# A decoder layer on one core: the first weight chunk loaded ahead of the small vectors and split in halves around the last token tile, and GpSimd's b1 split behind the second chunk's

## The chip, the core and the metric

One NeuronCore of a Trainium2 chip runs the whole layer as one program. The metric is the device time of one execution in microseconds. TensorE (PE) multiplies, VectorE (DVE), ScalarE (ACT) and GpSimd (POOL) do the work between, and SyncE (SP) issues most of the loads.

## What is computed

One decoder layer on 512 tokens of width 1024, in float32. Cut to what matters:

```
h = rms_norm(x, norm1_g)
z = h @ w_in                          # 1024 x 2560: xr, gr, q, k, v
xr = causal_depthwise_conv(xr, conv_w, conv_b)
y_rnn = rg_lru(xr, ...) * gelu(gr)    # gates from xr, then a scan over the tokens
y_attn = differential attention of q, k, v
x = x + concat(y_rnn, y_attn) @ w_out
x = x + moe_ffn(rms_norm(x), router_w, router_b, w1, b1, w2, b2)   # top 4 of 32 experts
```

## The kernel before

Each engine has its own instruction list, written out by hand, and runs it in order; semaphores tie the lists together. There is no scheduler: an instruction that waits holds up all that stand behind it on its engine.

Float32 products are made of two parts. A weight chunk (128 x 2048 elements, 1 MB) is loaded to raw. ScalarE rounds it to hi (hi_part, L717), VectorE makes lo = raw - hi (lo_part, L1007), and TensorE runs three matmuls for each product (three_passes, L364 to L366): hi by hi, lo by hi, hi by lo. The activations are split in the same way into ht_hi and ht_lo. w_in is ten such chunks, w_out four; chunk n goes to raw slot n mod 6.

The start of the program goes as follows. SP issues the four token tiles of x, norm1's gain behind the first, nine small loads into vec_rows (L450 to L458: convolution, biases, lambda, norm gains, router bias), then chunk 0, four loads of the lambda vectors (L469), and the other chunks. For each token tile t, ScalarE makes the root mean square (L741, L721, L722), VectorE scales the tile to xs (L1022), and TensorE transposes it in two groups of four (L1385) into banks of acc, group 2t + g in bank (2t + g) mod 7. ScalarE copies each group to ht_hi (L734), and VectorE makes ht_lo (L1014). Ahead of the last tile's ht pieces, both engines split chunk 0; behind them, chunk 1. TensorE then transposes the small vectors (L1389) once all nine have landed.

TensorE's projection is a list of steps, z_step(s), of 24 matmuls each with 512 columns (for k in 8: three passes). Steps 0 and 1 use chunk 0, steps 2 and 3 chunk 1. Step 0 waits for lo of chunk 0 and for all eight pieces of ht_lo. Behind step 1 stands lru_gate(0) (L1418, L1419), which needs the convolved first block, conv(0) (L1074, L1076).

On VectorE, conv(0) stands behind the setup chain: the transposed vectors are copied to vec (L1032), and some 25 operations on 1 to 8 elements in each partition (L1035 to L1062) make the constants, each one waiting for the one before. The chain also needs the lambda loads (L1038).

GpSimd loads four block-diagonal pieces, router_w and b1 at the start, makes constants, and then splits b1 into three bf16 parts (CAST L562, store L563, TENSOR_TENSOR L565). Behind this come the MEMSETs of route and item_off (L568 to L575) and, after the three stores, that of qm (L578).

Of the kernel before, what the change touches and what calls it, by code (L numbers as in the profile page):

```python
# [23 lines left out]
F32 = mybir.dt.float32  # L24
# [8 lines left out]
P = 128  # L33
RAW = 6
# [18 lines left out]
def layer_kernel(nc, x, norm1_g, w_in, conv_w, conv_b, lru_wa, lru_ba, lru_wx, lru_bx, lru_lambda,  # L53
# [25 lines left out]
    with ctx:  # L79
# [3 lines left out]
        def sem(name):  # L83
            return ctx.enter_context(nc.semaphore(name))
# [160 lines left out]
        x_loaded = [sem(f"x_loaded{n}") for n in range(NT)]  # L245
        gain_loaded = sem("gain_loaded")
        lo_vec = sem("lo_vec")
        raw_loaded = [sem(f"raw_loaded{n}") for n in range(RING)]
        y_stored = sem("y_stored")
        sums_stored = sem("sums_stored")  # L250
# [95 lines left out]
        def pre_chunk(n):  # L346
            return n, n % RAW, n % HI, 16 * (n // RAW + 1)
# [20 lines left out]
        def columns(t, k=KD):  # L368
            return t[:].rearrange("p (k n) -> p k n", k=k)
# [57 lines left out]
        def load_n_items(eng):  # L427
            eng.wait_ge(tables_ready, 1)
            return eng.value_load(item_e[0:1, ITEMS + 1:ITEMS + 2], min_val=E, max_val=ITEMS - 1)

        SS, RS, TMP, SOFT, LAM = 0, 4, 8, 12, 56
        SUMS, NMAX, INV = 36, 40, 44

# [6 lines left out]

        @block.sync
        def _(sp):
            for t in range(NT):
                sp.dma_start(xres[:, t, :], x[0, P * t:P * t + P, :]).then_inc(x_loaded[t], 16)
                if t == 0:
                    sp.dma_start(gain[:], norm1_g.broadcast_to([P, D])).then_inc(gain_loaded, 16)


            sp.wait_ge(vec_zero, 1)
            sp.dma_start(vec_rows[V_CW:V_CW + 16, :], conv_w[0].rearrange("j (c p) -> (j c) p", p=P))\  # L450
                .then_inc(vecs_loaded, 16)
            for at, v in ((V_CB, conv_b), (V_BA, lru_ba), (V_BX, lru_bx), (V_LAM, lru_lambda)):
                sp.dma_start(vec_rows[at:at + NC, :], v[0].rearrange("(c p) -> c p", p=P)).then_inc(vecs_loaded, 16)
            for at, v in ((V_QG, q_norm_g), (V_KG, k_norm_g)):
                sp.dma_start(vec_rows[at:at + 1, :].rearrange("o (h d) -> o h d", h=2),
                             v.unsqueeze(1).broadcast_to([1, 2, HD])).then_inc(vecs_loaded, 16)
            sp.dma_start(vec_rows[V_SG:V_SG + 1, :], subln_g).then_inc(vecs_loaded, 16)
            sp.dma_start(vec_rows[V_RB:V_RB + 1, 0:E], router_b).then_inc(vecs_loaded, 16)  # L458

            for n in range(PRE):  # L460
                if n >= RAW:

                    sp.wait_ge(chunk_used, n - RAW + 1)
                w, col = (w_in, COLS[n]) if n < N_IN else (w_out, CC * (n - N_IN))
                sp.dma_start(columns(raw[n % RAW]), w[0].rearrange("(k p) n -> p k n", p=P)[:, :, col:col + CC])\
                    .then_inc(raw_loaded[n % RAW], 16)
                if n == 0:
                    for k, v in enumerate((lambda_q1, lambda_k1, lambda_q2, lambda_k2)):
                        sp.dma_start(lam4[:, k, :], v.broadcast_to([P, HD])).then_inc(lam_loaded, 16)  # L469

            def load_chunk(chunk, c, e):
                w, rows, col = (w1, 2 * (c % 4), D * (c // 4)) if c < W1C else (w2, 2 * (c - W1C), 0)
                src = w[0, bass.ds(e, 1)].rearrange("o (k p) n -> p (o k) n", p=P)[:, rows:rows + 2, col:col + D]
                sp.dma_start(columns(raw[chunk[1]], 2), src).then_inc(raw_loaded[chunk[1]], 16)

            for c in range(W1C):
                chunk = first_chunk(c)
                slot = chunk[1]
                if slot < RAW:
                    sp.wait_ge(chunk_used, len(range(slot, PRE, RAW)) * RAW - RAW + slot + 1)  # L480
                elif slot == 6:
                    sp.wait_ge(sc_ready, NA)
                elif slot < 9:
                    sp.wait_ge(chunk_used, PRE)
                else:

                    for t in range(NT):
                        sp.wait_ge(h2_stored[t], 16)
                    sp.wait_ge(lgt_ps, NT)
                load_chunk(chunk, c, 0)  # L490

            def load_item(i, e, e_before):
                for c in range(PER):
                    chunk = loop_chunk(i, c)
                    sp.wait_ge(chunk_used, chunk[0] - RING + 1)
                    load_chunk(chunk, c, e if c < W1C else e_before)

            sp.wait_ge(gathered, 16)
            with sp.Fori(1, E) as i:
                load_item(i, i, i - 1)  # L500
            n_items = load_n_items(sp)
            with sp.If(n_items > E):
                with sp.Fori(E, n_items) as i:
                    e_before = sp.value_load(item_e[0:1, bass.ds(i - 1, 1)], min_val=0, max_val=E - 1)
                    e = sp.value_load(item_e[0:1, bass.ds(i, 1)], min_val=0, max_val=E - 1)
                    load_item(i, e, e_before)
            last = sp.value_load(item_e[0:1, ITEMS + 2:ITEMS + 3], min_val=E - 1, max_val=ITEMS - 2)
            e = sp.value_load(item_e[0:1, bass.ds(last, 1)], min_val=0, max_val=E - 1)
            for c in range(PER - W1C):
                sp.wait_ge(chunk_used, last * PER + (PRE + W1C + c - RING + 1))  # L510
                load_chunk(loop_chunk(last, c), W1C + c, e)
# [5 lines left out]
        def _(pool):  # L517
# [15 lines left out]
            for g, w in ((0, lru_wa), (1, lru_wx)):  # L533
                for h in range(2):
# [22 lines left out]
            pool.iota(spare[:], pattern=[[0, 1]], base=T, channel_multiplier=1,  # L557
                      allow_small_or_imprecise_dtypes=True).then_inc(consts_ready, 1)

            pool.wait_ge(b1_loaded, 16)  # L560
            for j in range(3):
                link(pool.tensor_copy(b1_part[j], b1_rows))  # L562
# [140 lines left out]
        def _(sc):  # L703
# [27 lines left out]
            def ht_hi_tile(t):  # L731
                for g in range(2):
                    sc.wait_ge(xt_ps, 2 * t + g + 1)
                    sc.activation(ht_hi[:, 4 * g:4 * g + 4, P * t:P * t + P],  # L734
                                  acc[:, (2 * t + g) % 7, :].rearrange("p (k n) -> p k n", k=4),
                                  ACT.Copy).then_inc(ht_hi_ready, 1)

            sc.wait_ge(ident_ready, 1)
# [256 lines left out]
        def _(dve):  # L995
# [14 lines left out]
            def ht_lo_tile(t):  # L1010
                for g in range(2):
                    dst = (slice(None), slice(4 * g, 4 * g + 4), slice(P * t, P * t + P))
                    dve.wait_ge(ht_hi_ready, 2 * t + g + 1)
                    dve.tensor_tensor(ht_lo[dst], acc[:, (2 * t + g) % 7, :].rearrange("p (k n) -> p k n", k=4),  # L1014
                                      ht_hi[dst].bitcast(F32), ALU.subtract).then_inc(ht_lo_ready, 1)

            dve.wait_ge(gain_loaded, 16)
            for t in range(NT):
# [4 lines left out]
                                         ALU.mult, ALU.mult).then_inc(xs_ready, 1)  # L1023
                if t >= 1:
                    ht_lo_tile(t - 1)
            lo_part(pre_chunk(0))
            ht_lo_tile(NT - 1)
            lo_part(pre_chunk(1))


# [341 lines left out]
        def _(pe):  # L1372
# [6 lines left out]
            for t in range(NT):  # L1379
                pe.wait_ge(xs_ready, t + 1)  # L1380
                for g in range(2):
                    if 2 * t + g >= 7:
                        pe.wait_ge(ht_lo_ready, 2 * t + g - 6)
                    for k in range(4):
                        ins = pe.transpose(acc[:, (2 * t + g) % 7, P * k:P * k + P],  # L1385
                                           xs[t % 2][:, P * (4 * g + k):P * (4 * g + k) + P], ident[:])
                    ins.then_inc(xt_ps, 1)
            pe.wait_ge(vecs_loaded, 16 * 9)
# [3 lines left out]
            def z_step(s):  # L1392
                kind, n = STEPS[s]
                chunk = pre_chunk(CHUNK[s])
                if s == 0 or LAST[s - 1]:
                    wait_split(chunk)
                if s == 0:
                    pe.wait_ge(ht_lo_ready, 2 * NT)
                if s >= 4:
                    wait_z_read(pe, s - 4)  # L1400
                for k in range(KD):
                    if kind == "v":
                        t = n % NT
                        stationary, dst = [m[:, k, P * t:P * t + P] for m in (ht_hi, ht_lo)], acc[:, s % 4, 0:CC]
                        moving = [m[:, k, :] for m in parts(chunk)]
                    else:
                        col = P * (n % 2)
                        stationary, dst = [m[:, k, col:col + P] for m in parts(chunk)], acc[:, s % 4, :]
                        moving = [m[:, k, :] for m in (ht_hi, ht_lo)]
                    ins = three_passes(pe, dst, stationary, moving, k == 0, k == KD - 1)  # L1410
                ins.then_inc(chunk_used if LAST[s] else z_ready, 1)
# [313 lines left out]
```

## Time and profile before

| | |
|---|---|
| median of 3 runs | 1445.66 us (1445.45 to 1448.38) |
| the profiled execution | 1445.83 us |
| its span, first to last instruction | 1444.2 us |
| TensorE busy | 1391.7 us (96%) |
| VectorE busy | 1249.5 us (87%) |
| ScalarE busy | 1007.4 us (70%) |
| POOL busy | 411.1 us (28%) |

The time of an execution is its span and what the profile does not show around it, 1.6 us here. Busy times are unions over the span. A matmul that a row shows as 0.39 us long is pipelined: the distance between the starts of two of them is what one costs.

### The profile page before, as it was taken

The numbers are of one execution on the slowest core, as the hardware profiler recorded it, in microseconds if no ns is written. First come the engines' busy times: TensorE is split into PE (matmuls) and PEld (weight loads), VectorE is DVE, ScalarE is ACT, GpSimd is POOL, SyncE is SP. The second block draws the span as 40 slices with busy tenths as digits, with TensorE's granted clock in tenths as the row PEclk, the third lists the DMA queues.
The fourth block names the chain that finished last, engine by engine and source line by source line (L and its number), as shares of the span: only waits on it lengthen the run. The fifth ranks groups of instructions, "written<-read, shape, count | busy, mean of one in ns | idle before, by whom it ended". The sixth has DMA issues, their size and how long they took to land.

```text
span 1444.2 us, 20829 instructions
## 1 busy us (share of the span) xinstructions
PE 1391.7 (96%) x6775; PEld 1119.3 (78%) x6775; DVE 1249.5 (87%) x1030; ACT 1007.4 (70%) x851; POOL 411.1 (28%) x523
## 2 busy tenths in 40 slices
PE   5999899789999999999999999999999999999996
PEld 4777679468888888888888888888888888888885
DVE  6746653699999999999999999999999999999994
ACT  5765761467777777777777777777777777777773
POOL 6000010323332433333333333333233333332332
PEclk9999999799999999999999999999999999999999
DMA  9223003699999999999999999999999999999981
GB/s 294 89 76 99 31 1 110 212 404 351 375 357 366 371 372 364 368 370 365 364 383 355 370 373 368 375 362 365 362 374 362 363 368 376 362 373 370 369 300 17
DMA packets 136019, 443.56 MB, mean 307 GB/s; under 512 B 16751, under 2 KB 31516, under 8 KB 135996
## 3 DMA queue, kind: packets, MB, share of 16 engines
q1 hardware_dynamic: 120380, 420.13, 78.1%
q0 software_dynamic: 14320, 18.41, 5.5%
q10 hardware_dynamic: 1296, 4.72, 0.8%
q8 instruction: 14, 0.23, 0.1%
q14 instruction: 9, 0.07, 0.0%
HBM read 439.65 MB, written 21.89 MB: 320 GB/s over the span
## 4 chain that ended last, share of the span: by engine, by line
PE 89%; DVE 4%; ACT 4%; issue 1%; DMA 1%; SPq 1%; POOL 1%; POOLq 0%; DVEq 0%; ACTq 0%
PE acc L364 27%; PE acc L365 27%; PE acc L366 26%; PE acc L1575 2%; PE acc L1582 2%; DVE lo L1007 1%; DMA raw<-in_w_in 1%; PE acc L1618 1%; PE acc L1441 1%; ACT prob L845 1%; ACT hi L717 1%; PE acc L1530 1%; PE acc L1427 0%; DVE small L1137 0%; PE acc L1592 0%
## 5 line engine op out<-in xcount | busy, mean ns | idle before, releaser
L717 ACT ACTIVATE hi<-raw 128x2048 fp32r<-128x2048 f32 x398 | 762.8, 1918 | 281.6 <-PE acc L366 278.6
L1007 DVE TENSOR_TENSOR lo<-raw,hi 128x2048 fp32r<-128x2048 f32 x398 | 907.3, 2287 | 59.7 <-ACT hi L717 59.5
L364 PE MATMUL acc<-hi,xt_hi 128*128 128x512 f32 x1024 | 414.0, 404 | 4.0 <-DVE lo L1007 4.0
L365 PE MATMUL acc<-lo,xt_hi 128*128 128x512 f32 x1024 | 401.2, 392 | 0.0
L366 PE MATMUL acc<-hi,xt_lo 128*128 128x512 f32 x1024 | 400.7, 391 | 0.0
L364 PEld LDWEIGHTS acc<-hi,xt_hi 128*128 128x128 f32 x1024 | 192.4, 188 | 51.3 <-issue 8.0
L366 PEld LDWEIGHTS acc<-hi,xt_lo 128*128 128x128 f32 x1024 | 192.2, 188 | 43.9
L365 PEld LDWEIGHTS acc<-lo,xt_hi 128*128 128x128 f32 x1024 | 192.5, 188 | 36.7
L364 PE MATMUL acc<-hi,at_hi 128*128 128x512 f32 x512 | 204.6, 400 | 0.0
L365 PE MATMUL acc<-lo,at_hi 128*128 128x512 f32 x512 | 202.3, 395 | 0.0
L366 PE MATMUL acc<-hi,at_lo 128*128 128x512 f32 x512 | 200.1, 391 | 0.0
L620 POOL DMA_INDIRECT out<-y_sb,y_idx x33 | 105.0, 3180 | 115.9 <-ACT y_sb L937 115.9
L637 POOL TENSOR_TENSOR held<-learned,ones 128x2 f32<-128x2 f32 x33 | 30.5, 923 | 338.5 <-PE acc L1575 338.5
L366 PEld LDWEIGHTS acc<-hi,at_lo 128*128 128x128 f32 x512 | 96.2, 188 | 22.6
L364 PEld LDWEIGHTS acc<-hi,at_hi 128*128 128x128 f32 x512 | 96.4, 188 | 21.3
L365 PEld LDWEIGHTS acc<-lo,at_hi 128*128 128x128 f32 x512 | 96.1, 188 | 19.5
L645 POOL TENSOR_TENSOR y_gate<-held,ones 128x1 f32<-128x1 f32 x32 | 27.7, 865 | 253.1 <-DMA out<-y_sb,y_idx 253.1
L585 POOL DMA_DIRECT2D b1row<-b_parts x132 | 70.9, 541 | 26.7 <-issue 16.3
L626 POOL TENSOR_TENSOR pos_cur<-pos,item_off 128x4 f32 (+1 forms) x34 | 65.3, 1921 | 15.3 <-issue 12.6
L364 PE MATMUL acc<-ht_hi,hi 128*128 128x512 f32 x128 | 53.9, 421 | 4.9 <-DVE ht_lo L1014 4.9
L365 PE MATMUL acc<-ht_lo,hi 128*128 128x512 f32 x128 | 50.6, 395 | 0.0
L366 PE MATMUL acc<-ht_hi,lo 128*128 128x512 f32 x128 | 50.4, 394 | 0.0
(266 smaller groups left out, 1468.6 us busy)
## 6 DMA issues: line engine op xcount, KB each, us to landing
raw<-in_w SPq DMA_DIRECT2D x384, 1024.0 KB, 7.4
raw<-in_w_in SPq DMA_DIRECT2D x10, 1024.0 KB, 10.5
raw<-in_w_out SPq DMA_DIRECT2D x4, 1024.0 KB, 5.0
b1row<-b_parts POOLq DMA_DIRECT2D x132, 3.0 KB, 4.9
xres<-in_x SPq DMA_DIRECT2D x4, 512.0 KB, 7.7
h_rows<-h ACTq DMA_DIRECT2D x4, 512.0 KB, 2.8
out<-xres ACTq DMA_DIRECT2D x4, 512.0 KB, 10.6
xg<-h_rows,tok_idx POOLq DMA_INDIRECT x34, 6.7
```

Source lines behind the costliest of these rows:

```text
L364: pe.matmul(out_ap, weights[0], moving[0], start=first, stop=False)
L365: pe.matmul(out_ap, weights[0], moving[1], start=False, stop=False)
L366: return pe.matmul(out_ap, weights[1], moving[0], start=False, stop=last)
L585: pool.dma_start(b1row[STRIP * q + 1:STRIP * q + 4, :], b1_parts[:, bass.ds(e, 1), 512 * q:512 * q + 512].rearrange("j o n -> j (o n)"))\
L620: pool.indirect_dma_start(out[0], bass.IndirectOffsetOnAxis(ap=y_idx[:, 0:1], axis=0), y_sb[:], None, bounds_check=T - 1, oob_is_err=False ...
L626: pool.tensor_tensor(pos_cur[:], pos[:, bass.ds(e, 1), :].rearrange("p o t -> p (o t)"), item_off[:, bass.ds(n, 1)].broadcast_to([P, NT]), ...
L637: pool.tensor_tensor(held[0][:], learned[:, 1:3], ones[:, 0:2], ALU.mult).then_inc(held_ready, 1)
L645: pool.tensor_tensor(y_gate[:], held[2][:, 1:2], ones[:, 0:1], ALU.mult).then_inc(y_gate_ready, 1)
L717: sc.activation(hi[s][:], raw[slot][:], ACT.Copy).then_inc(hi_ready, 1)
L1007: dve.tensor_tensor(lo[slot][:], raw[slot][:], hi[s][:].bitcast(F32), ALU.subtract).then_inc(lo_vec, 1)
L1575: ins = pe.transpose(acc[:, bank, P * k:P * k + P], xg[:, P * (4 * g + k):P * (4 * g + k) + P], ident[:])
L1582: ins = pe.transpose(acc[:, 6, P * k:P * k + P], act[:, P * (4 * half + k):P * (4 * half + k) + P], ident[:])
```

## The change

SP issues chunk 0 right behind the x tiles, ahead of the nine small loads, and chunk 1 behind these, ahead of the lambda loads. VectorE makes lo of chunk 0 in two halves (four of the eight k each), the first ahead of the last tile's ht_lo and the second behind it. TensorE's step 0 begins with the first half and seven pieces of ht_lo, and waits for the second half and the eighth piece at k = 4. So that this step can write bank 0 of acc before the last piece of ht_lo has been read, the last group of transposes goes to bank 1 (X_BANK). GpSimd's split of b1 waits for lo_vec 2, which is lo of chunk 1.

```diff
--- before.py
+++ after.py
@@ -245,6 +245,7 @@
         x_loaded = [sem(f"x_loaded{n}") for n in range(NT)]
         gain_loaded = sem("gain_loaded")
         lo_vec = sem("lo_vec")
+        lo_half = sem("lo_half")
         raw_loaded = [sem(f"raw_loaded{n}") for n in range(RING)]
         y_stored = sem("y_stored")
         sums_stored = sem("sums_stored")
@@ -428,6 +429,8 @@
             eng.wait_ge(tables_ready, 1)
             return eng.value_load(item_e[0:1, ITEMS + 1:ITEMS + 2], min_val=E, max_val=ITEMS - 1)
 
+        X_BANK = (0, 1, 2, 3, 4, 5, 6, 1)
+
         SS, RS, TMP, SOFT, LAM = 0, 4, 8, 12, 56
         SUMS, NMAX, INV = 36, 40, 44
 
@@ -440,11 +443,16 @@
 
         @block.sync
         def _(sp):
+            def load_pre(n):
+                w, col = (w_in, COLS[n]) if n < N_IN else (w_out, CC * (n - N_IN))
+                sp.dma_start(columns(raw[n % RAW]), w[0].rearrange("(k p) n -> p k n", p=P)[:, :, col:col + CC])\
+                    .then_inc(raw_loaded[n % RAW], 16)
+
             for t in range(NT):
                 sp.dma_start(xres[:, t, :], x[0, P * t:P * t + P, :]).then_inc(x_loaded[t], 16)
                 if t == 0:
                     sp.dma_start(gain[:], norm1_g.broadcast_to([P, D])).then_inc(gain_loaded, 16)
-
+            load_pre(0)
 
             sp.wait_ge(vec_zero, 1)
             sp.dma_start(vec_rows[V_CW:V_CW + 16, :], conv_w[0].rearrange("j (c p) -> (j c) p", p=P))\
@@ -457,16 +465,14 @@
             sp.dma_start(vec_rows[V_SG:V_SG + 1, :], subln_g).then_inc(vecs_loaded, 16)
             sp.dma_start(vec_rows[V_RB:V_RB + 1, 0:E], router_b).then_inc(vecs_loaded, 16)
 
-            for n in range(PRE):
+            load_pre(1)
+            for k, v in enumerate((lambda_q1, lambda_k1, lambda_q2, lambda_k2)):
+                sp.dma_start(lam4[:, k, :], v.broadcast_to([P, HD])).then_inc(lam_loaded, 16)
+            for n in range(2, PRE):
                 if n >= RAW:
 
                     sp.wait_ge(chunk_used, n - RAW + 1)
-                w, col = (w_in, COLS[n]) if n < N_IN else (w_out, CC * (n - N_IN))
-                sp.dma_start(columns(raw[n % RAW]), w[0].rearrange("(k p) n -> p k n", p=P)[:, :, col:col + CC])\
-                    .then_inc(raw_loaded[n % RAW], 16)
-                if n == 0:
-                    for k, v in enumerate((lambda_q1, lambda_k1, lambda_q2, lambda_k2)):
-                        sp.dma_start(lam4[:, k, :], v.broadcast_to([P, HD])).then_inc(lam_loaded, 16)
+                load_pre(n)
 
             def load_chunk(chunk, c, e):
                 w, rows, col = (w1, 2 * (c % 4), D * (c // 4)) if c < W1C else (w2, 2 * (c - W1C), 0)
@@ -557,6 +563,7 @@
             pool.iota(spare[:], pattern=[[0, 1]], base=T, channel_multiplier=1,
                       allow_small_or_imprecise_dtypes=True).then_inc(consts_ready, 1)
 
+            pool.wait_ge(lo_vec, 2)
             pool.wait_ge(b1_loaded, 16)
             for j in range(3):
                 link(pool.tensor_copy(b1_part[j], b1_rows))
@@ -732,7 +739,7 @@
                 for g in range(2):
                     sc.wait_ge(xt_ps, 2 * t + g + 1)
                     sc.activation(ht_hi[:, 4 * g:4 * g + 4, P * t:P * t + P],
-                                  acc[:, (2 * t + g) % 7, :].rearrange("p (k n) -> p k n", k=4),
+                                  acc[:, X_BANK[2 * t + g], :].rearrange("p (k n) -> p k n", k=4),
                                   ACT.Copy).then_inc(ht_hi_ready, 1)
 
             sc.wait_ge(ident_ready, 1)
@@ -1011,7 +1018,7 @@
                 for g in range(2):
                     dst = (slice(None), slice(4 * g, 4 * g + 4), slice(P * t, P * t + P))
                     dve.wait_ge(ht_hi_ready, 2 * t + g + 1)
-                    dve.tensor_tensor(ht_lo[dst], acc[:, (2 * t + g) % 7, :].rearrange("p (k n) -> p k n", k=4),
+                    dve.tensor_tensor(ht_lo[dst], acc[:, X_BANK[2 * t + g], :].rearrange("p (k n) -> p k n", k=4),
                                       ht_hi[dst].bitcast(F32), ALU.subtract).then_inc(ht_lo_ready, 1)
 
             dve.wait_ge(gain_loaded, 16)
@@ -1023,8 +1030,12 @@
                                          ALU.mult, ALU.mult).then_inc(xs_ready, 1)
                 if t >= 1:
                     ht_lo_tile(t - 1)
-            lo_part(pre_chunk(0))
+            dve.wait_ge(hi_ready, 1)
+            dve.tensor_tensor(lo[0][:, 0:CH // 2], raw[0][:, 0:CH // 2], hi[0][:, 0:CH // 2].bitcast(F32), ALU.subtract)\
+                .then_inc(lo_half, 1)
             ht_lo_tile(NT - 1)
+            dve.tensor_tensor(lo[0][:, CH // 2:CH], raw[0][:, CH // 2:CH], hi[0][:, CH // 2:CH].bitcast(F32), ALU.subtract)\
+                .then_inc(lo_vec, 1)
             lo_part(pre_chunk(1))
 
 
@@ -1379,10 +1390,10 @@
             for t in range(NT):
                 pe.wait_ge(xs_ready, t + 1)
                 for g in range(2):
-                    if 2 * t + g >= 7:
-                        pe.wait_ge(ht_lo_ready, 2 * t + g - 6)
+                    if 2 * t + g == 7:
+                        pe.wait_ge(ht_lo_ready, X_BANK[7] + 1)
                     for k in range(4):
-                        ins = pe.transpose(acc[:, (2 * t + g) % 7, P * k:P * k + P],
+                        ins = pe.transpose(acc[:, X_BANK[2 * t + g], P * k:P * k + P],
                                            xs[t % 2][:, P * (4 * g + k):P * (4 * g + k) + P], ident[:])
                     ins.then_inc(xt_ps, 1)
             pe.wait_ge(vecs_loaded, 16 * 9)
@@ -1392,13 +1403,17 @@
             def z_step(s):
                 kind, n = STEPS[s]
                 chunk = pre_chunk(CHUNK[s])
-                if s == 0 or LAST[s - 1]:
+                if s == 0:
+                    pe.wait_ge(lo_half, 1)
+                    pe.wait_ge(ht_lo_ready, 2 * NT - 1)
+                elif LAST[s - 1]:
                     wait_split(chunk)
-                if s == 0:
-                    pe.wait_ge(ht_lo_ready, 2 * NT)
                 if s >= 4:
                     wait_z_read(pe, s - 4)
                 for k in range(KD):
+                    if s == 0 and k == KD // 2:
+                        pe.wait_ge(ht_lo_ready, 2 * NT)
+                        wait_split(chunk)
                     if kind == "v":
                         t = n % NT
                         stationary, dst = [m[:, k, P * t:P * t + P] for m in (ht_hi, ht_lo)], acc[:, s % 4, 0:CC]
```

On SP, before, from the last but one of the small loads on. raw<-in_w_in is a weight chunk, h_rnn is the place of vec_rows, k_sb that of the lambda vectors:

```order
L457 DMA h_rnn<-in_subln_g 1x128
L458 DMA h_rnn<-in_router_b 1x32
L465 DMA raw<-in_w_in 128x8x256
L469 DMA k_sb<-in_lambda_q 128x64
L469 DMA k_sb<-in_lambda_k 128x64
L469 DMA k_sb<-in_lambda_q 128x64
L469 DMA k_sb<-in_lambda_k 128x64
```

The same part of the program on SP now, from the last x tiles on:

```order
L452 DMA xres<-in_x 128x1024 x3
L448 DMA raw<-in_w_in 128x8x256
L458 DMA h_rnn<-in_conv_w 16x128 [waits vec_zero]
L461 DMA h_rnn<-in_conv_b 4x128
L461 DMA h_rnn<-in_lru_ba 4x128
L461 DMA h_rnn<-in_lru_bx 4x128
L461 DMA h_rnn<-in_lru_lambda 4x128
L463 DMA h_rnn<-in_q_norm_g 1x2x64
L463 DMA h_rnn<-in_k_norm_g 1x2x64
L465 DMA h_rnn<-in_subln_g 1x128
L466 DMA h_rnn<-in_router_b 1x32
L448 DMA raw<-in_w_in 128x8x256
```

Chunk 0 moved past nine small loads, and the four lambda loads moved behind chunk 1.

On VectorE, before, from the last but one tile's ht_lo to the start of the setup chain:

```order
L1014 TENSOR_TENSOR ht_lo<-acc,ht_hi 128x4x128 [waits ht_hi_ready] x2
L1007 TENSOR_TENSOR lo<-raw,hi 128x2048 [waits hi_ready]
L1014 TENSOR_TENSOR ht_lo<-acc,ht_hi 128x4x128 [waits ht_hi_ready] x2
L1007 TENSOR_TENSOR lo<-raw,hi 128x2048 [waits hi_ready]
L1032 COPY vec<-acc 128x64 [waits vec_t]
```

And now:

```order
L1021 TENSOR_TENSOR ht_lo<-acc,ht_hi 128x4x128 [waits ht_hi_ready] x2
L1034 TENSOR_TENSOR lo<-raw,hi 128x1024 [waits hi_ready]
L1021 TENSOR_TENSOR ht_lo<-acc,ht_hi 128x4x128 [waits ht_hi_ready] x2
L1037 TENSOR_TENSOR lo<-raw,hi 128x1024
L1014 TENSOR_TENSOR lo<-raw,hi 128x2048 [waits hi_ready]
L1043 COPY vec<-acc 128x64 [waits vec_t]
```

The one operation on chunk 0 became two around the last tile's two ht_lo; the chain behind it is the same.

On GpSimd, before, from the last of the constants (IOTA) to the b1 split:

```order
L557 IOTA consts 128x1 [waits pool_own]
L562 CAST qm<-qm 128x512 [waits b1_loaded]
L563 DMA b_parts<-qm 128x512 [waits pool_own]
L565 TENSOR_TENSOR qm<-qm 128x512
L562 CAST qm<-qm 128x512 [waits pool_own]
```

And now:

```order
L563 IOTA consts 128x1 [waits pool_own]
L569 CAST qm<-qm 128x512 [waits b1_loaded,lo_vec]
L570 DMA b_parts<-qm 128x512 [waits pool_own]
L572 TENSOR_TENSOR qm<-qm 128x512
L569 CAST qm<-qm 128x512 [waits pool_own]
```

The instructions are the same, and the first CAST has one more semaphore to wait for; the MEMSETs behind the split move with it.

## Rows read from the trace of the kernel before

**Rows 1.** The page: busy time, share of the span and instructions of TensorE

```profile
PE 1391.7 (96%) x6775; PEld 1119.3 (78%) x6775; DVE 1249.5 (87%) x1030; ACT 1007.4 (70%) x851; POOL 411.1 (28%) x523
```

**Rows 2.** Timeline of TensorE: start, us, line, operation, output<-inputs, [idle before <-releaser]

```profile
19.17 0.37 PE L1389 MATMUL acc<-ident,h_rnn 64*128 64x64 f32 x1
24.48 0.76 PE L364 MATMUL acc<-ht_hi,hi 128*128 128x512 f32 x1 [4.95 <-DVE ht_lo L1014]
...
28.03 0.43 PE L366 MATMUL acc<-ht_hi,lo 128*128 128x512 f32 x1
...
36.91 0.39 PE L366 MATMUL acc<-ht_hi,lo 128*128 128x512 f32 x1
38.30 1.13 PE L1418 MATMUL acc<-h_rnn,bd 128*128 128x512 f32 x2 [1.01 <-DVE h_rnn L1076]
```

**Rows 3.** Timeline of ScalarE, chunks 0 and 1

```profile
18.26 1.91 ACT L717 ACTIVATE hi<-raw 128x2048 fp32r<-128x2048 f32 x1 [0.98 <-DMA raw<-in_w_in]
...
22.91 1.91 ACT L717 ACTIVATE hi<-raw 128x2048 fp32r<-128x2048 f32 x1 [1.77 <-DMA raw<-in_w_in]
```

**Rows 4.** Timeline of VectorE, 15 to 40 us

```profile
15.93 1.28 DVE L1022 SCALAR_TENSOR_TENSOR v_sb<-xres,small,gain 128x1024 f32<-128x1024 f32 x1
...
20.20 2.93 DVE L1007 TENSOR_TENSOR lo<-raw,hi 128x2048 fp32r<-128x2048 f32 x1 [1.79 <-ACT hi L717]
23.06 1.27 DVE L1014 TENSOR_TENSOR ht_lo<-acc,ht_hi 128x512 fp32r<-128x512 f32 x2
24.85 2.29 DVE L1007 TENSOR_TENSOR lo<-raw,hi 128x2048 fp32r<-128x2048 f32 x1 [0.52 <-ACT hi L717]
27.06 0.22 DVE L1032 COPY vec<-acc 128x64 f32<-128x64 f32 x1
27.31 0.56 DVE L1035 TENSOR_SCALAR small<-vec 128x4 f32<-128x4 f32 x1
...
29.61 1.68 DVE L1047 TENSOR_SCALAR small<-small 128x4 f32<-128x4 f32 x1
...
32.13 1.35 DVE L1053 SCALAR_TENSOR_TENSOR small<-small 128x4 f32<-128x4 f32 x7
...
35.94 2.32 DVE L1076 SCALAR_TENSOR_TENSOR h_rnn<-acc,vec,h_rnn 128x511 f32<-128x511 f32 x3
```

**Rows 5.** Timeline of SyncE's DMA issues

```profile
3.34 0.47 SPq L450 DMA_DIRECT2D h_rnn<-in_conv_w  x1
...
7.92 0.41 SPq L465 DMA_DIRECT2D raw<-in_w_in  x1
...
12.13 67.08 SPq L465 DMA_DIRECT2D raw<-in_w_in  x9
```

**Rows 6.** Timeline of POOL (GpSimd)

```profile
16.89 1.35 POOL L565 TENSOR_TENSOR qm<-qm 128x512 f32<-128x512 f32 x1
18.30 0.61 POOL L562 CAST qm<-qm 128x512 bf16<-128x512 f32 x1
...
19.81 1.17 POOL L565 TENSOR_TENSOR qm<-qm 128x512 f32<-128x512 f32 x1
21.04 2.56 POOL L562 CAST qm<-qm 128x512 bf16<-128x512 f32 x1
...
24.45 1.40 POOL L568 MEMSET route<- 128x1536 bf16 x1
...
27.14 0.71 POOL L571 MEMSET route<- 128x128 bf16 x1
...
29.45 1.81 POOL L578 MEMSET qm<- 128x2048 f32 x1 [0.46 <-DMA b_parts<-qm]
```

**Rows 7.** Stretches: length, busy us of PE, PEld, DVE, ACT, POOL, granted clock, DMA share, GB/s

```profile
20.10:23.20 3.10, 0.00 (x0) 0.00 (x0) 3.00 (x2) 1.33 (x4) 3.04 (x2) 1.00 1.08 367
...
38.30:51.90 13.60, 13.60 (x55) 10.26 (x56) 10.64 (x13) 9.33 (x10) 0.00 (x0) 1.00 0.24 79
...
267.00:281.00 14.00, 9.16 (x22) 3.70 (x23) 7.39 (x15) 4.30 (x3) 4.73 (x8) 0.51 0.35 102
```

## The prediction

> **What bounds the kernel now.** I read the page first. TensorE is busy for 1391.7 us of the 1444.2 us span [rows 1], so whatever delays TensorE's own stream near the start comes out at the end nearly whole, and a delay on any other engine counts only where TensorE waits for it. Then I read TensorE's timeline of the first 40 us. There are two such places [rows 2]. The first projection matmul starts at 24.48 after 4.95 us of idling; what ended the wait was VectorE's last piece of ht_lo. The second comes 48 matmuls later: the last of them starts at 36.91, and lru_gate(0) (L1418) starts at 38.30 after 1.01 us of idling, for conv(0), the last L1076 on VectorE. TensorE takes its work in order, so no later projection step can pass that gate. The start of L1418 is therefore the number to forecast, not the start of the first matmul. Behind the gate the stream is solid: 13.60 us busy out of 13.60 [rows 7].
>
> What sets each place is read from the timelines of ScalarE and VectorE [rows 3, 4]. ScalarE turns chunk 0 at 18.26, when its load lands, then the last token tile's ht_hi, and chunk 1 at 22.91, again when its load lands. VectorE follows: lo of chunk 0 at 20.20, ht_lo at 23.06, lo of chunk 1 at 24.85; at 27.06 the chain of small vector operations begins (L1032 to L1062), and conv(0) ends at 35.94 + 2.32 = 38.26. That is the chain behind L1418.
>
> **The change, part by part. The loads.** Chunk 0 is issued where the small vectors begin now, at 3.34 instead of 7.92 [rows 5]; chunk 1 is issued ahead of the four lambda loads, where 7.92 + 0.41 = 8.33 is today instead of 12.13, so up to 3.8 us earlier. But an earlier issue isn't an earlier landing: chunk 0 stays behind the same x tiles, and the small vectors that it passes are a few KB. The transfers are limited by bytes while chunk 1 comes in: 367 GB/s at a DMA share of 1.08 [rows 7]. I take 0.16 us for chunk 0, so ScalarE starts on it at h = 18.10. The bounds: no earlier than 17.28 (18.26 less the 0.98 that ScalarE idled [rows 3]), and no gain at all, 18.26. For chunk 1 more goes away: the lambda loads and the b1 stores that share the engines with it now. Its 1.05 MB takes 2.9 us at 367 GB/s, so it lands between h + 2.9 and h + 4.65 (today's spacing, 22.91 - 18.26); I take h + 3.1 = 21.2.
>
> **VectorE up to chunk 1.** lo starts 1.94 us after hi started (20.20 - 18.26). Today it takes 2.93 us where the same operation on chunk 1 takes 2.29: it started while a POOL TENSOR_TENSOR ran from 19.81 to 20.98 [rows 4, 6]. With POOL held back that 0.64 is gone. A half is some 1.12 us, a piece of ht_lo 0.60 (two in 1.27), the whole lo 2.2. So: first half at h + 1.94 = 20.04, ht_lo at 21.16 and 21.76, second half at 22.36, lo of chunk 1 at 23.5, provided its hi is ready: hi needs 1.94 us from h + 3.1, so 23.15, and it is. The vector chain starts at s = h + 7.6 = 25.7, 1.36 us earlier than today. If chunk 1 lands later than h + 3.4, s moves with it one for one.
>
> **TensorE's first step** now needs the first half and seven pieces of ht_lo: 21.16 + 0.68 + 0.14 = 21.98, 2.5 us earlier than 24.48. The second half and the eighth piece are due twelve matmuls later. Eight starts take 28.03 - 24.48 = 3.55 us, so that is over 4 us on, at 26 or later, and the half is done by 23.5: hidden. The nine small loads must land before the transpose L1389, at 19.17 today [rows 2], which now has until 21.9; behind chunk 0, which lands near 18.1, they have 3 us to spare. The new bank for the last transposes waits for two pieces of ht_lo, done long before: nothing. Both steps take 12.8 us as now (24.48 to 36.91 plus a matmul), so TensorE is at the gate at 34.8.
>
> **The chain now meets POOL.** From its first row to the end of conv(0) the chain took 38.26 - 27.06 = 11.2 us, of which 1.9 were lost to POOL: L1035 took 0.56 during a POOL MEMSET, and L1047 took 1.68 and ended with the qm MEMSET (29.45 + 1.81 = 31.26), where the seven L1053 on as many elements took 1.35 together, 0.19 each [rows 4, 6]. Clean, it is 9.3 us. The new wait puts the three CASTs and two TENSOR_TENSORs of the b1 split, and the MEMSETs queued behind them, beside this chain. POOL starts at s + 0.15, with the durations of [rows 6]: CAST to 0.76, DMA issue, TENSOR_TENSOR 1.66 to 2.83, CAST to 3.50, TENSOR_TENSOR 4.53 to 5.6, CAST to 6.27, then MEMSET of route 7.13 to 8.53. Three meetings show what POOL's reading operations and two-input operations do to each other: VectorE's lo waited 0.64 us as above; the CAST at 21.04 took 2.56 instead of 0.61 and ended after lo did; and the POOL TENSOR_TENSOR at 16.89 took 1.35 instead of 1.17 beside a VectorE operation that ran to 17.21. So I let each block the other to its end. Walking the chain through POOL's list: L1035 loses 0.37 to the first CAST, L1042 0.56 to the first TENSOR_TENSOR, L1047 0.28 to the second CAST, the second of the seven L1053 0.93 to the second TENSOR_TENSOR, the third 0.46 to the third CAST, L1056 1.06 to the route MEMSET, L1060 0.1. That is 3.76 us against 1.9 today. The bounds are 0 (nothing is blocked; the MEMSETs then come after the chain) and about 5 (all of the 4.2 us of reading operations and some MEMSETs). Conv(0) ends at 25.7 + 9.3 + 3.76 = 38.8, and the gate starts at 38.8 instead of 38.30: **+0.5 us**. The 2.5 us won on the first step become waiting.
>
> The pairs TENSOR_SCALAR against CAST (L1035, L1047) stand in no row; a MEMSET against TENSOR_SCALAR is the nearest. The Trainium skill, SBUF — State Buffer, section Who interferes with whom, has one exclusive lock for these engines: a VectorE operation in a two-port mode, or with two SBUF inputs against a GpSimd operation that reads, blocks or is blocked until the other ends. By that rule the sum is the one above; without those two pairs it would be 0.65 us less.
>
> **TensorE's clock.** The idle time before the gate grows from 1.0 to 38.8 - 34.8 = 4.0 us. After the 4.95 us of idling, starts were 0.44 us apart until 28.03 (3.55 us for eight) and 0.228 after that (8.88 us for 39): the 1.2 GHz level and then the 2.4 GHz one, and it cost 8 x 0.216 = 1.7 us. In 267 to 281, where TensorE was busy for 9.16 us of 14, the granted clock was 0.51 [rows 7]; after the 1.01 us it did not fall. So 4.0 us probably drops it, at 0 to 1.8 us; I take **+1.5**, since part of the slow time may pass in the wait itself.
>
> **Sum:** +0.5 + 1.5 = +2.0 us on the profiled execution's 1445.83 (its span 1444.2 and 1.6 around it), which stands 0.17 above the median 1445.66. Against the median: 1447.7.
>
> **Rivals.** (a) The blocks are as above, but the clock holds: +0.5, 1446.2. For it: TensorE has 12.8 us of full work behind it when it starts to idle, which it had not ahead of 24.48. Against it: 4.0 us of idling is nearer to the 4.95 that left it slow than to the 1.01 that did not. (b) POOL's reading operations slow the tiny operations little, since these need the port for a moment: conv(0) ends at 25.7 + 9.3 = 35.0, TensorE arrives at 34.8, the clock holds, and -3.25 us gives 1442.4. Against it: L1047, with four elements, took as long as the MEMSET beside it. (c) Half of the blocks: -1.4 with the clock up, 1444.3. (d) Slower: chunk 1's load doesn't come forward and lands near 22.9 as today, because the order of issue doesn't matter where bytes do, or the small loads hold up the queue. Then the chain starts at 27.06, conv(0) ends at 40.1, +1.9, and with the clock at 1.5 that is +3.4, 1449.1. It decides from a landing at about 22.0 on. For it: the share of the transfers was full all the time; against it: the lambda and b1 transfers do leave its way. That the first chunk itself doesn't come earlier is already in my sum.
>
> **How the numbers follow.** My case (blocks and lower clock) 0.50, its own range 1446.3 to 1449.3; (a) 0.18; (b) 0.12; (c) 0.10; (d) 0.10. The likeliest gives 1447.7. For 8 in 10 I leave out the far part of (b) below 1443.2 and what (d) puts above 1449.4. This kernel's measurement tells changes over 0.2%, 2.9 us, from none: under 1442.8 or over 1448.6. Faster is most of (b), 0.11; slower is (d) and the upper part of my case, 0.21; the rest, 0.68, is no measurable change.
>
> **What the profile after would show.** ScalarE's first hi at 17.9 to 18.3, chunk 1's at 21.0 to 21.5; lo in two halves of 1.1 to 1.2 us; the first projection matmul near 22.0; POOL idle until 25.8; L1042, L1047, two of L1053 and L1056 long, and each ending with a POOL operation; L1418 near 38.8 after 4 us of idling, and matmul starts 0.43 us apart behind it. It is wrong if the gate starts before 37.5 or after 39.8, if the chain's operations stay at 0.16 us beside CASTs, or if the matmuls behind the gate are at full clock.

## The result and the profile after

The changed kernel takes 1448.24 us in the median of 22 runs (1444.69 to 1451.01), the kernel before 1445.68 (22 runs, 1444.04 to 1448.38). The ratio is 1.0016, with a 95% interval of 1.001 to 1.0022: slower by 2.6 us, where +2.0 was forecast, and inside what a 0.2% bound calls no change. The profiled execution took 1449.91 with a span of 1448.3, which is 1.7 us above its own median and 4.1 above the profiled execution before; where the part lies that is not the change is told at the end of this section.

TensorE's timeline of the changed kernel, with the columns of [rows 2]:

```profile
21.77 0.76 PE L365 MATMUL acc<-ht_hi,hi 128*128 128x512 f32 x1 [2.15 <-DVE ht_lo L1021]
...
27.88 0.40 PE L367 MATMUL acc<-ht_hi,lo 128*128 128x512 f32 x1
...
35.41 0.39 PE L367 MATMUL acc<-ht_hi,lo 128*128 128x512 f32 x1
38.59 2.08 PE L1433 MATMUL acc<-h_rnn,bd 128*128 128x512 f32 x2 [2.79 <-DVE h_rnn L1087]
40.46 1.57 PE L1434 MATMUL acc<-h_rnn,bd 128*128 128x512 f32 x2
41.38 0.87 PE L365 MATMUL acc<-ht_hi,hi 128*128 128x512 f32 x1
```

The first projection matmul starts 2.7 us earlier than in [rows 2], at 21.77, and the gate, L1433 here, starts 0.29 us later, at 38.59: what was won at the front is waited away behind step 1, 2.79 us of it. Then the two products of the gate run at half speed: from the gate's start to that of the next step 2.79 us pass (38.59 to 41.38), where it was 1.43 before (38.30 to 39.73). From there on TensorE is 1.7 us late. The next step's first row before, and the first head_squares before and after:

```profile
39.73 0.79 PE L364 MATMUL acc<-ht_hi,hi 128*128 128x512 f32 x1
...
85.92 1.10 PE L1427 MATMUL acc<-gb,half_ones 128*128 128x512 f32 x2 [0.80 <-ACT qrs L722]
```

```profile
87.66 1.10 PE L1442 MATMUL acc<-gb,half_ones 128*128 128x512 f32 x2 [0.80 <-ACT qrs L729]
```

The loads and ScalarE, SP's issues first (the time beside the start is how long the issue held up the queue):

```profile
3.30 0.61 SPq L448 DMA_DIRECT2D raw<-in_w_in  x1
3.96 3.61 SPq L458 DMA_DIRECT2D h_rnn<-in_conv_w  x1
...
11.30 0.40 SPq L448 DMA_DIRECT2D raw<-in_w_in  x1
11.75 3.36 SPq L470 DMA_DIRECT2D k_sb<-in_lambda_q  x1
```

```profile
17.85 1.91 ACT L724 ACTIVATE hi<-raw 128x2048 fp32r<-128x2048 f32 x1 [0.46 <-DMA raw<-in_w_in]
...
20.93 1.91 ACT L724 ACTIVATE hi<-raw 128x2048 fp32r<-128x2048 f32 x1 [0.20 <-DMA raw<-in_w_in]
```

Chunk 0, issued 4.6 us earlier, is taken up 0.41 us earlier (17.85 for 18.26). Chunk 1 was issued only 0.8 us earlier, since the first small load behind chunk 0 held SP up for 3.61 us, and yet it is taken up 2.0 us earlier, 3.08 behind chunk 0.

VectorE, from the first half of lo to conv(0), and POOL beside it:

```profile
19.80 1.23 DVE L1034 TENSOR_TENSOR lo<-raw,hi 128x1024 fp32r<-128x1024 f32 x1 [1.30 <-ACT hi L724]
20.94 1.28 DVE L1021 TENSOR_TENSOR ht_lo<-acc,ht_hi 128x512 fp32r<-128x512 f32 x2
22.14 1.22 DVE L1037 TENSOR_TENSOR lo<-raw,hi 128x1024 fp32r<-128x1024 f32 x1
23.27 2.29 DVE L1014 TENSOR_TENSOR lo<-raw,hi 128x2048 fp32r<-128x2048 f32 x1
25.47 0.22 DVE L1043 COPY vec<-acc 128x64 f32<-128x64 f32 x1
25.72 0.53 DVE L1046 TENSOR_SCALAR small<-vec 128x4 f32<-128x4 f32 x1
...
27.61 0.73 DVE L1053 TENSOR_TENSOR small<-small 128x1 f32<-128x1 f32 x1 [0.51 <-ACT small L759]
...
28.56 0.45 DVE L1058 TENSOR_SCALAR small<-small 128x4 f32<-128x4 f32 x1
...
29.45 1.64 DVE L1061 TENSOR_TENSOR small<-small 128x4 f32<-128x4 f32 x1
...
31.32 1.63 DVE L1064 SCALAR_TENSOR_TENSOR small<-small 128x4 f32<-128x4 f32 x7
...
33.19 0.85 DVE L1067 TENSOR_SCALAR small<-small 128x4 f32<-128x4 f32 x1
...
36.22 2.32 DVE L1087 SCALAR_TENSOR_TENSOR h_rnn<-acc,vec,h_rnn 128x511 f32<-128x511 f32 x3
```

```profile
25.62 0.61 POOL L569 CAST qm<-qm 128x512 bf16<-128x512 f32 x1 [12.78 <-DVE lo L1014]
...
27.13 1.18 POOL L572 TENSOR_TENSOR qm<-qm 128x512 f32<-128x512 f32 x1
28.37 0.61 POOL L569 CAST qm<-qm 128x512 bf16<-128x512 f32 x1
...
29.88 1.18 POOL L572 TENSOR_TENSOR qm<-qm 128x512 f32<-128x512 f32 x1
31.12 0.64 POOL L569 CAST qm<-qm 128x512 bf16<-128x512 f32 x1
...
32.61 1.40 POOL L575 MEMSET route<- 128x1536 bf16 x1
```

Read the two fences against each other, by the ends. L1046 ends at 26.25 and the CAST at 26.23; L1053 at 28.34 and the TENSOR_TENSOR at 28.31; L1058 at 29.01, the CAST at 28.98; L1061 at 31.09, the TENSOR_TENSOR at 31.06; L1067 at 34.04, the MEMSET at 34.01. Operations that take 0.16 or 0.17 us by themselves, on one to four elements in each partition, don't end until the POOL operation that they meet has ended, 0.02 to 0.03 us behind it. L1061 had even started first, at 29.45, 0.43 us ahead of the TENSOR_TENSOR at 29.88. From 25.47 to 38.54 the chain takes 13.07 us, for 11.2 before [rows 4].

Of the 4.1 us between the two profiled executions, 1.74 are there at head_squares. Most of the rest is TensorE's clock in places that the change doesn't touch. Stretches of the changed kernel, with the columns of [rows 7]:

```profile
21.70:27.90 6.20, 6.13 (x15) 4.81 (x16) 5.56 (x9) 1.63 (x4) 1.97 (x3) 1.00 1.08 350
...
38.10:41.50 3.40, 2.91 (x5) 1.36 (x5) 3.36 (x4) 0.00 (x0) 0.72 (x1) 0.51 0.69 238
...
260.00:267.00 7.00, 5.57 (x25) 4.12 (x24) 3.79 (x15) 1.35 (x4) 0.59 (x1) 0.51 0.74 276
...
1424.00:1427.40 3.40, 3.40 (x11) 2.84 (x12) 2.69 (x2) 2.31 (x3) 1.22 (x1) 0.51 0.39 45
```

The second is the gate. The last two are the router, where the clock was low for nearly the whole stretch, and the end of the expert loop, where eleven matmuls met the low clock. The same places before, where they come 1.7 and 2.9 us earlier:

```profile
258.30:265.30 7.00, 4.74 (x25) 3.50 (x24) 4.44 (x20) 1.35 (x4) 1.10 (x2) 0.76 0.77 283
...
1421.10:1424.50 3.40, 3.40 (x17) 2.88 (x18) 3.02 (x3) 2.73 (x3) 1.26 (x1) 1.00 0.36 45
```

No run ties them to the change: in the profiled execution of the loads alone (below), whose first head_squares is 0.3 us earlier than before, the clock is low at the end of the loop too, 0.51 in 1422.0 to 1425.4. They are a part of why single executions of one kernel lie several us apart, so the time of one profiled execution is no measure of a change here; the medians are.

The first stretch, the start of the projection, needs a caution. Its granted clock reads 1.00, and yet its matmuls start 0.44 us apart, the pace of the low clock. What is said below of a low clock at the start rests on that pace alone; at the gate the pace and the granted clock agree.

### The profile page after: what moved, and what is told of

It reads as the page before. It is cut to its first block, busy times and chain, and to the rows that moved or that the text cites. A ratio compares the mean times of both kernels' runs of the same rounds, so it can differ in the third digit from the quotient of the medians.

```text
span 1448.3 us, 20832 instructions
## 1 busy us (share of the span) xinstructions
PE 1397.1 (96%) x6775; PEld 1122.8 (78%) x6775; DVE 1250.8 (86%) x1031; ACT 1007.5 (70%) x851; POOL 401.5 (28%) x523
## 4 chain that ended last, share of the span: by engine, by line
PE 89%; DVE 4%; ACT 4%; issue 1%; DMA 1%; POOL 1%; SPq 0%; POOLq 0%; DVEq 0%; ACTq 0%
PE acc L365 27%; PE acc L366 27%; PE acc L367 26%; PE acc L1590 2%; PE acc L1597 2%; DMA raw<-in_w_in 1%; DVE lo L1014 1%; PE acc L1633 1%; PE acc L1456 1%; ACT prob L852 1%; ACT hi L724 1%; PE acc L1545 1%; PE acc L1442 0%; PE acc L1607 0%; DVE small L1148 0%
## 5 line engine op out<-in xcount | busy, mean ns | idle before, releaser
L652 POOL TENSOR_TENSOR y_gate<-held,ones 128x1 f32<-128x1 f32 x32 | 22.3, 696 | 255.7 <-DMA out<-y_sb,y_idx 255.7
## 6 DMA issues: line engine op xcount, KB each, us to landing
out<-xres ACTq DMA_DIRECT2D x4, 512.0 KB, 11.2
```

The lines of the kernel that those rows point to most:

```text
L652: pool.tensor_tensor(y_gate[:], held[2][:, 1:2], ones[:, 0:1], ALU.mult).then_inc(y_gate_ready, 1)
```

## The experiments

All are compared with the kernel before on the same chip, whose median there was 1445.6 to 1445.7.

**The hold taken away.** Of the changed kernel:

```diff
-            pool.wait_ge(lo_vec, 2)
             pool.wait_ge(b1_loaded, 16)
```

> The changed kernel without GpSimd's wait for lo_vec 2; the loads and the halves stay. My theory (the b1 split beside the setup chain is what makes the change slower): the split runs at 15.7 to 24 again, blocks the first half of lo for about 1 us and leaves the chain with some 1.9 us of lost time instead of 3.4. The chain starts near 26.3, the gate L1433 near 37.5, TensorE idles about 1 us ahead of it and its clock holds: about 1445.0, that is 0.7 below the kernel before and 3 below the changed one. Rival (the new order of loads is what costs): still 1448.

Measured: 1444.83, ratio 0.999 (0.9982 to 0.9999), 0.8 below the kernel before. The gate starts at 36.96 after 1.15 us of idling:

```profile
36.96 1.13 PE L1432 MATMUL acc<-h_rnn,bd 128*128 128x512 f32 x2 [1.15 <-DVE h_rnn L1086]
```

The halves of lo now take 1.41 and 1.65 us instead of 1.23 and 1.22, and the only operation of the chain that is held up is L1061 (a TENSOR_SCALAR, L1062 in the changed kernel, as its lines are one lower here), 1.50 us long beside the qm MEMSET. The wait alone turns a small gain into the loss.

**The hold behind the chain.**

```diff
-            pool.wait_ge(lo_vec, 2)
+            pool.wait_ge(setup3, 1)
             pool.wait_ge(b1_loaded, 16)
```

> The changed kernel with GpSimd waiting for setup3 (the end of the setup chain) instead of lo_vec 2, so that the b1 split runs beside neither lo nor the chain. My theory: every operation of the chain at its free length, L1085 at about 31.6, conv(0) done at 34.8, TensorE itself arrives last at 35.8 and doesn't idle: the gate starts at 35.9, 2.4 us earlier than in the kernel before, clock up: 1443.2. Rival (GpSimd has no part in it; the chain is as long by itself): 1448. Rival (the split now blocks lo of chunk 2 and conv(1), and the loss comes back at the second gate): 1445 to 1446.

Measured: 1442.49, ratio 0.9975 (0.9967 to 0.9984): 3.1 us below the kernel before, 5.7 below the changed one, and the fastest version of this study. VectorE and TensorE:

```profile
25.45 0.22 DVE L1043 COPY vec<-acc 128x64 f32<-128x64 f32 x1
25.70 0.17 DVE L1046 TENSOR_SCALAR small<-vec 128x4 f32<-128x4 f32 x1
...
28.62 1.35 DVE L1064 SCALAR_TENSOR_TENSOR small<-small 128x4 f32<-128x4 f32 x7
...
32.43 2.31 DVE L1087 SCALAR_TENSOR_TENSOR h_rnn<-acc,vec,h_rnn 128x511 f32<-128x511 f32 x3
34.67 2.46 DVE L1014 TENSOR_TENSOR lo<-raw,hi 128x2048 fp32r<-128x2048 f32 x1
```

```profile
34.93 1.02 PE L1433 MATMUL acc<-h_rnn,bd 128*128 128x512 f32 x2
...
82.44 1.10 PE L1442 MATMUL acc<-gb,half_ones 128*128 128x512 f32 x2 [0.79 <-ACT qrs L729]
```

The chain starts where it did (25.45) and conv(0) ends at 34.74: 9.29 us, against 13.07. The same 25 operations cost 3.78 us less because POOL is silent; that is the price of the meetings, measured by taking them away. TensorE arrives just behind the end of conv(0), and the gate starts at 34.93 without idling, 1 us earlier than I expected and 3.4 earlier than before. The split now meets lo of chunk 2, which takes 2.46 instead of 2.28. Nothing comes back at TensorE by head_squares: 82.44, 3.5 us earlier than before.

**Whole lo in the changed kernel** (the two halves are one lo_part(pre_chunk(0)) again, ahead of the last ht_lo, and step 0 waits for all of it; the hold stays).

```diff
-            dve.wait_ge(hi_ready, 1)
-            dve.tensor_tensor(lo[0][:, 0:CH // 2], raw[0][:, 0:CH // 2], hi[0][:, 0:CH // 2].bitcast(F32), ALU.subtract)\
-                .then_inc(lo_half, 1)
+            lo_part(pre_chunk(0))
             ht_lo_tile(NT - 1)
...
-                    pe.wait_ge(lo_half, 1)
-                    pe.wait_ge(ht_lo_ready, 2 * NT - 1)
+                    wait_split(chunk)
+                    pe.wait_ge(ht_lo_ready, 2 * NT)
```

> The changed kernel with lo of chunk 0 in one operation ahead of the last ht_lo, as before, the loads and GpSimd's wait unchanged. The first projection matmul starts about 1.7 us later (23.4), the gate at 38.6 as in the changed kernel, since the chain sets it; TensorE idles about 2 us instead of 2.8. Theory A: the halves buy only waiting, so the time is not worse than the changed kernel's, and where the shorter wait leaves the clock up more often it is better: 1446.3 to 1448. Theory B (an earlier first matmul is worth its 1.7 us at the end): 1449.9.

Measured: 1446.51, ratio 1.0006 (0.9997 to 1.0015). The first matmul is 1.6 us later than in the changed kernel, the gate is where it was, and the time is 1.7 us shorter:

```profile
23.40 0.76 PE L365 MATMUL acc<-ht_hi,hi 128*128 128x512 f32 x1 [4.05 <-DVE ht_lo L1021]
...
38.50 1.13 PE L1426 MATMUL acc<-h_rnn,bd 128*128 128x512 f32 x2 [1.57 <-DVE h_rnn L1083]
```

Theory A: TensorE idles 1.57 us, and L1426 takes 1.13 us as in [rows 2], so the clock held. An earlier first matmul ahead of an unmoved gate is worth less than nothing here; the size of that, 1.7 us, is uncertain by about 1.2, by the spread of the runs.

**The wait filled.** Of the changed kernel, the output unchanged:

```diff
                 z_step(s)
+                if s == 1:
+                    for k in range(12):
+                        pe.matmul(acc[:, 5, :], ht_hi[:, k % KD, 0:P], ht_hi[:, k % KD, :], start=True, stop=True)
                 if s in GATES:
```

> The changed kernel with 12 needless matmuls of 512 columns (2.7 us at full clock) into bank 5 of acc between step 1 and the first gate; the output is unchanged, since the gate overwrites the bank. They fill the time in which TensorE idles. Theory (of the 2.6 us, 1.7 are the clock that falls in the wait): the gate starts at 38.6 to 38.8, its matmuls at full clock: 1446.3, 1.9 below the changed kernel. Rival (the low clock behind the gate costs nothing at the end, or has another cause): 1448 or, with the fill added, up to 1449.

Measured: 1445.9, ratio 1.0 (0.9991 to 1.0009), 2.3 below the changed kernel. The fill is L1465:

```profile
34.17 2.88 PE L1465 MATMUL acc<-ht_hi 128*128 128x512 f32 x12
38.61 1.12 PE L1433 MATMUL acc<-h_rnn,bd 128*128 128x512 f32 x2 [1.56 <-DVE h_rnn L1087]
```

The gate starts at the same 38.6, and its matmuls have their full speed. Needless work makes the program faster: most of the 2.6 us is the clock, not the 0.3 us by which the gate is late. In the profiled execution the first head_squares starts at 86.21, 1.45 us earlier than in the changed kernel; the 2.3 between the medians is uncertain by about 1.1, by the spread of the runs.

**The hold alone.** Of the kernel before:

```diff
+            pool.wait_ge(lo_vec, 2)
             pool.wait_ge(b1_loaded, 16)
```

> The kernel before with only GpSimd's wait for lo_vec 2 added; old order of loads, whole lo. Theory (the hold alone is the loss): the setup chain starts near 26.8, runs beside the b1 split as in the changed kernel and takes the same 13.1 us to the end of conv(0), so the gate starts at 39.8, 1.5 later than in the kernel before; TensorE idles about 3 us and its clock falls: 1448.9. Rival (the loss needs the new order of loads): 1445.6 or less.

Measured: 1448.51, ratio 1.0018 (1.0009 to 1.0028). One line gives the loss of the whole change. In the profiled execution:

```profile
40.49 2.07 PE L1419 MATMUL acc<-h_rnn,bd 128*128 128x512 f32 x2 [2.87 <-DVE h_rnn L1077]
```

The gate was 0.7 us later than expected (40.49 for 39.8), since the chain starts at 27.38 and not at 26.8; to the end of conv(0) it takes 13.06 us, as in the changed kernel, and the low clock behind the gate is as expected. This execution took 1451.83, 3.3 above the median.

**The loads alone.** Of the kernel before, the new order of loads and X_BANK; whole lo, no hold:

```diff
+            load_pre(0)
             sp.wait_ge(vec_zero, 1)
...
+            load_pre(1)
             for k, v in enumerate((lambda_q1, lambda_k1, lambda_q2, lambda_k2)):
```

> The kernel before with only the new order of loads (and the other bank for the last transposes); whole lo, the b1 split at once. Theory: the loads alone are the gain; the gate comes about 1.1 earlier than in the kernel before, as without the hold (36.96 there with the halves): 1444.5 to 1445.0. Rival (the loads are hidden without the halves): 1445.6.

Measured: 1445.61, ratio 1.0001 (0.9991 to 1.001), 0.6 or more above what I expected. VectorE and the gate:

```profile
20.07 3.67 DVE L1013 TENSOR_TENSOR lo<-raw,hi 128x2048 fp32r<-128x2048 f32 x1 [1.04 <-ACT hi L723]
```

```profile
25.09 0.77 PE L365 MATMUL acc<-ht_hi,hi 128*128 128x512 f32 x1 [4.94 <-DVE ht_lo L1020]
...
38.10 1.03 PE L1425 MATMUL acc<-h_rnn,bd 128*128 128x512 f32 x2
```

lo of chunk 0 runs across POOL's second TENSOR_TENSOR (20.42 to 21.59) and takes 3.67 us instead of 2.29; the first matmul is later than before, at 25.09, TensorE arrives last at the gate, and the gate is 0.2 us earlier. Without silence on POOL the earlier load was lost in lo, in this execution (1448.16, 2.6 above the median).

**The MEMSETs first.** Of the changed kernel, the block from link(pool.memset(route[:], 0.0)) to the last item_off is moved ahead of the hold:

```diff
+            link(pool.memset(route[:], 0.0))
...
+            pool.memset(item_off[:, ITEMS:ITEMS + 1], 0.0).then_inc(route_zero, 1)
             pool.wait_ge(lo_vec, 2)
```

> The changed kernel with the MEMSETs and the IOTA of route and item_off ahead of the wait for lo_vec 2 instead of behind the b1 split. Theory (each meeting costs what its row shows): L1067, 0.86 long beside the route MEMSET, and L1071, 0.27, return to 0.17; the chain is 0.8 shorter, the gate at 37.8, TensorE idles 2.0 instead of 2.8 and its clock falls less often: 1446.0 to 1447.5. Rival (the operations would be as slow without the MEMSETs): 1448.2.

Measured: 1445.48, ratio 1.0002 (0.9993 to 1.0011), 2.8 below the changed kernel and 0.5 below the range that I gave. The operation that met the MEMSET is short again, the one that met a TENSOR_TENSOR is not:

```profile
29.66 1.62 DVE L1061 TENSOR_TENSOR small<-small 128x4 f32<-128x4 f32 x1
...
33.39 0.17 DVE L1067 TENSOR_SCALAR small<-small 128x4 f32<-128x4 f32 x1
```

```profile
38.00 1.12 PE L1433 MATMUL acc<-h_rnn,bd 128*128 128x512 f32 x2 [2.72 <-DVE h_rnn L1087]
```

The gate gains 0.6 us. In this execution the clock held after 2.72 us of idling, where it fell after 2.79 and 2.87 in two others, and the first head_squares, at 85.61, is 2.1 us earlier than in the changed kernel. That would explain why the median gained more than the chain did, if the clock held in most executions, which one trace can't show; what decides it is not settled by these runs.

**Whole lo with the hold behind the chain.** The second and the third edit together:

> The kernel with the b1 split behind the setup chain, but with whole lo of chunk 0. There TensorE, not the chain, comes last at the gate, so here the later first matmul (23.4 instead of 21.75) counts: TensorE arrives at 36.9 (with whole lo and the hold it was at 38.50 - 1.57), the gate at 36.9 instead of 35.7: 1443.7, 1.2 above the kernel with halves. Rival (the halves are worth nothing anywhere): 1442.5.

Measured: 1445.17, ratio 0.9996 (0.9987 to 1.0005), 2.7 above the kernel with halves:

```profile
36.56 1.02 PE L1426 MATMUL acc<-h_rnn,bd 128*128 128x512 f32 x2
```

The gate is 1.63 us later than the 34.93 with halves. The other 1.1 us between the medians are not explained by these rows; each median is uncertain by about 1.2 to 1.3. The sign is clear: where TensorE arrives last, halves pay, and where the chain does (whole lo in the changed kernel), they cost.

## Why the prediction was right, and the steps that missed

**The loads and the halves.** "An earlier issue isn't an earlier landing" held: 17.85 against my 18.10, and 3.08 us to chunk 1 against 3.1. The issue of chunk 1 itself missed: I put it at 8.33, and it came at 11.30, held up by the load behind chunk 0. The landing didn't show it. lo in halves took 1.23 and 1.22 us, the vector chain started at 25.47 (25.7 forecast), the first matmul at 21.77 (21.98).

**The chain meets POOL.** Forecast 13.1 us to the end of conv(0), measured 13.07; the part due to POOL was put at 3.76 and is 3.78 by the kernel whose split stands behind the chain. That the two sums agree to 0.02 is luck, since three of the seven meetings differ. Four are within 0.01 of the forecast (L1046 0.36, L1053 0.57, L1058 0.28, L1071 0.10). The second TENSOR_TENSOR caught L1061, not the second L1064, and cost 1.48 instead of 0.93; the third CAST cost 0.28 instead of 0.46, and L1067 lost 0.68 and not 1.06. So +0.55 and -0.56 cancel. L1061 is a step that I had wrong: my walk let an operation pass that starts ahead of POOL's, and this one, 0.43 us ahead and 0.16 long by itself, didn't pass. (My list also gave the second TENSOR_TENSOR 1.07 us, 4.53 to 5.6, where its row has 1.17; that is 0.1 us at most.) The Trainium skill, SBUF — State Buffer, section Who interferes with whom, gave the two pairs that no row of the kernel before had, TENSOR_SCALAR against CAST: by that rule the trace agrees, 0.53 and 0.45 us for operations of 0.17. That the wait lasts to the other's end, as it says, is what all five ends above show. That the first to issue is served first, as it also says, is not what L1061 shows if its recorded start is its issue; this is open. It was the hold that made the loss: alone it gives 1.0018, and the change without it 0.999.

**The gate.** Forecast 38.8, measured 38.59, +0.29 instead of +0.5.

**TensorE's arrival** missed as well. I moved the 12.8 us of steps 0 and 1 as a block, to 34.8. They took 14.0: 14 starts, 0.44 us each, lie between 21.77 and 27.88 at the pace of the low clock, where it had been 8 (24.48 to 28.03). That is a matter of the execution more than of the change: with the wait filled, the same steps began at 21.79 and were done by 34.17. So TensorE arrived near 35.8 and idled 2.79 us instead of 4.0. It didn't move the sum, since the chain came last anyway, but it made the fall of the clock less certain than I thought.

**The clock.** Forecast +1.5, in the profiled execution 1.45 by head_squares (1.74 less the gate's 0.29). That this is most of the loss is shown by the filled wait: same gate, full clock, 2.3 us less. The sum is +2.56 against +2.0. The extra 0.6 is no larger than the uncertainty of the ratio, 0.9 us to either side.

**The rivals.** The clock holding (a), as with the fill or with MEMSETs first, gives about 1445.5 to 1445.9, near the 1446.2 worked out for it. Blocks that don't take (b) fall by the rows; what they would have given, -3.25, is what the kernel with the hold behind the chain measures, -3.1. Half of the blocks (c) falls too: the chain lost 3.78 us, not 1.9. Chunk 1 landing as late as before (d) didn't happen, since it was taken up at 20.93; the hold alone, where it did, is close to it: 1448.51 for 1449.1.

## What to carry to other kernels

When one engine's work is moved out of another's way, ask what it is moved next to: a chain of tiny dependent VectorE operations is a worse neighbour for GpSimd than one large operation, since each meeting can cost a whole GpSimd operation (here up to 1.48 us, beside one of 1.18) and none hides another: 3.78 us in the chain, where one whole lo lost 0.64 before and 1.38 with the loads alone. Follow a hold until nothing on the path is left beside it; here one semaphore further made 5.7 us of difference. A first instruction that starts earlier was worth nothing while an in-order wait behind it didn't move, and the longer idling can cost TensorE's clock, which was the larger part of the loss here.

## What the runs showed of the hardware that was not expected

- In the changed kernel the small load issued on SP right behind a 1 MB chunk held the queue for 3.61 us (behind chunk 0) and 3.36 us (behind chunk 1), where the next ones took 0.29 to 0.72. Of the 4.6 us by which chunk 0's issue came forward, chunk 1's issue kept 0.8. A large load ahead is not enough for it: in the kernel before, the small load right behind chunk 0, at 8.38, was issued in 0.63 us. What makes the difference was not tried.
- A large VectorE operation that started 0.35 us ahead of a GpSimd TENSOR_TENSOR (20.07 and 20.42, loads alone) still took 1.38 us longer than it does alone. POOL's DMA issue was under way when it started (19.82 to 20.40); what made it come second was not tried. L1061 of the changed kernel is the same case on four elements: POOL's DMA issue ran from 29.28 to 29.86, L1061 started at 29.45 and the TENSOR_TENSOR at 29.88.
- By the pace of the starts, the low clock at the start of the projection lasted 3.6 us of work in the kernel before (24.48 to 28.03) and 6.1 in the changed one (21.77 to 27.88). In the kernel with the wait filled, whose start is the same up to there, the starts were 0.43 us apart only until 24.48:

```profile
24.48 0.51 PE L365 MATMUL acc<-ht_hi,hi 128*128 128x512 f32 x1
```

- The clock fell in a wait of 2.79 and one of 2.87 us, and held in waits of 2.72, 1.57 and 1.56. These are traces of different kernels, so that one and the same kernel comes out with it or without is not shown. The 22 runs of the changed kernel suggest it: three took 1444.69 to 1445.13, the other 19 from 1446.93 up, and they lie 6.3 us apart in all, for 4.3 before.
